# First projection woven between the modulation panels, with the modulation applied by quarters (hybrid diffusion block, fp32, one core)

## What was changed

Loads: the first eight chunks are issued at once, as before. The order of the ring is new: the first four `w_in` chunks stand at positions 16, 25, 34 and 35 of it, among the 32 chunks of the modulation. The panels are computed in the order 0, 4, 1, 5, 2, 6, 3, 7, so that each pair gives shift and scale of one quarter of the channels (`ADA_ORDER`). `streams(q)` then scales one quarter (normalisation and gain in one instruction), ScalarE adds the shift and writes the high part, and VectorE writes the low part. Wide chunks 0 to 3 are placed behind the panels 3, 5 and 7 of the new order, the last two together; chunks 4 to 7 follow as before. The squares of streams and taps go from VectorE to ScalarE, with VectorE adding them up, so that the mean squares take two matmuls and not sixteen. The taps and spectra use two PSUM banks in turn. The hyena filter work starts ahead of the first panel, and its inputs are issued ahead of the two streams. In the narrow panels ScalarE makes both PSUM copies, of which VectorE made one.

```diff
+ADA_ORDER = (0, 4, 1, 5, 2, 6, 3, 7)
+ADA_AT = (0, 4, 8, 12, 17, 21, 26, 30)
+WIDE_AT = (16, 25, 34, 35, 40, 41, 42, 43)
+EARLY_LOADS = [*range(14), 16, 14, 15, *range(17, 23), 25, 23, 24, *range(26, 32), 34, 32, 33, 35]
...
+        sq = [arena[:, 1024 * b:1024 * b + 1024].rearrange("p (s k t) -> p s k t", s=2, k=2) for b in range(5)]
+        rbc = mac[:, 0]
+        late = CONST_AT["idft"][0]
+        tsq = con[:, late:late + 2048].rearrange("p (n d c) -> p n d c", n=2, d=2)
+        tsum = [con[:, late + 2048:late + 2560], mac[:, 1]]
...
-            for s in range(RING):
-                load(0, s, w_ada[s], first=True)
-            with sp.Fori(1, T_WIDE) as i:
-                for s in range(RING):
-                    load(i, s, w_ada[i * RING + s])
-
-            with sp.Fori(0, 8) as i:
+            source = {at + q: w_ada[4 * a + q] for at, a in zip(ADA_AT, ADA_ORDER) for q in range(4)}
+            source.update({at: w_in[q] for q, at in enumerate(WIDE_AT[:4])})
+            for at in EARLY_LOADS:
+                load(at // RING, at % RING, source[at], first=at < RING)
+            for s in range(4):
+                load(T_WIDE, 4 + s, w_ada[4 * ADA_FIRST + s])
+
+            with sp.Fori(1, 8) as i:
                 for s in range(4):
                     load(i + T_WIDE, s, w_in[i * 4 + s])
                 for s in range(4):
@@ -419,15 +425,18 @@
...
-            def ada_panel(a, turn, slot0):
+            def ada_panel(a, turn, slot0, weave=None):
 
                 pe.wait_ge(ada_copied, START + a)
                 for q in range(4):
-                    chunk(turn, slot0 + q)
+                    slot = (slot0 + q) % RING
+                    chunk(turn + (slot0 + q) // RING, slot)
                     for k in range(4):
-                        last = mm(PS[32 * k:32 * k + 32, 6, :], silu_c[:, 4 * q + k, :], ring[:, slot0 + q, k, :],
+                        last = mm(PS[32 * k:32 * k + 32, 6, :], silu_c[:, 4 * q + k, :], ring[:, slot, k, :],
                                   start=q == 0, stop=q == 3, tile_position=(0, 32 * k))
                     last.then_inc(ring_out, 1)
+                    if weave:
+                        weave(q)
 
             def ada_turn(a):
 
@@ -492,15 +501,16 @@
             def filter_input(i):
                 if i == 0:
...
 
             def mean_squares():
-                for kt in range(KT):
-                    pe.wait_ge(sq_ready, kt + 1)
-                    mm(PS[:, 5, :], ones, sq[:, kt % 2], start=kt == 0, stop=kt == KT - 1).then_inc(norm_mm, 1)
+                pe.wait_ge(sq_added, 7)
+                for k in range(2):
+                    last = mm(PS[:, 0, :], ones, sq[4][:, :, k, :], start=k == 0, stop=k == 1)
...
             def filter_taps(o):
                 if o == 0:
@@ -508,67 +518,86 @@
                     pe.wait_ge(in_fw3, 16)
                 for u in range(4):
                     nt, d = u // 2, u % 2
-                    if o:
-                        pe.wait_ge(spec_copied, u + 1)
-                    mm(PS[:, u, :], fh[0:64, nt * P:(nt + 1) * P],
+                    if u >= 2:
+                        pe.wait_ge(tap_used, 4 * o + u - 1)
+                    elif o:
...
-                        last = mm(PS[:, 4, 4 * o + c:4 * o + c + 1], tsum[:, o, c * P:(c + 1) * P], ones[:, 0:1])
+                        last = mm(PS[:, 4, 4 * o + c:4 * o + c + 1], tsum[o][:, c * P:(c + 1) * P], ones[:, 0:1])
                 last.then_inc(tnorm_mm, 1)
 
+            def wide_chunk(n, turned=None):
+                i, q = n // 4, n % 4
+                slot = WIDE_AT[n] % RING
+                for k in range(4):
+                    kt = 4 * q + k
+                    if k % 2 == 0:
+                        pe.wait_ge(early_split_lo, 2 * n + k // 2 + 1)
+                    if i == 0:
+                        pe.wait_ge(both_low, 2 * (kt + 1))
+                    high, low = both_hi[kt // 8][:, kt % 8], norm_r[:, :, kt, :]
+                    for c in range(4):
+                        wh, wl = wide_hi[n % 2][:, k, c * P:(c + 1) * P], ring_r[:, slot, k, c * P:(c + 1) * P]
+                        mm(PS[:, c, :], wl, high, start=kt == 0, stop=False)
+                        mm(PS[:, c, :], wh, low, start=False, stop=False)
+                        last = mm(PS[:, c, :], wh, high, start=False, stop=kt == KT - 1)
+                    if k == 0 and turned is not None:
+                        ada_turn(turned)
+                last.then_inc(ring_out, 1)
+
+            filter_input(0)
             pe.wait_ge(silu_ready, 1)
-            for a in range(ADA_FIRST):
-                ada_panel(a, a // 2, 4 * (a % 2))
-                if a == 0:
-                    pe.wait_ge(in_con, 16)
-                ada_turn(a)
-                if a == 0:
-                    mean_squares()
-                if a in (1, 2):
-                    filter_input(a - 1)
-                if a in (3, 5):
-                    filter_taps((a - 3) // 2)
-                if a in (4, 6):
-                    filter_spectrum((a - 4) // 2)
-                if a == 6:
-                    filter_norm()
-
-
-            pe.wait_ge(spec_copied, 8)
+            ada_panel(0, 0, ADA_AT[0], weave=lambda q: filter_input(1) if q == 1 else None)
+            filter_taps(0)
+            pe.wait_ge(in_con, 16)
+            ada_turn(0)
+            filter_spectrum(0)
+            filter_taps(1)
+            mean_squares()
+            ada_panel(1, 0, ADA_AT[1])
+            filter_spectrum(1)
+            ada_turn(1)
+            ada_panel(2, 0, ADA_AT[2])
+            ada_turn(2)
+            ada_panel(3, 0, ADA_AT[3])
...
+            wide_chunk(2, turned=7)
+            wide_chunk(3)
+            ada_panel(ADA_FIRST, T_WIDE, 4)
             pe.wait_ge(tnorm_root, 1)
-            for i in range(2):
-                if i:
...
+            pe.wait_ge(kv_dve, 2)
+            pe.wait_ge(kv_act, 2)
+            wide_chunk(4)
+            wide_chunk(5, turned=ADA_FIRST)
+            wide_chunk(6)
+            wide_chunk(7)
+            ada_panel(ADA_FIRST + 1, T_WIDE + 1, 4)
 
...
-            late = CONST_AT["idft"][0]
+            act.dma_start(fin[0:64, :], filt_in).then_inc(in_filt, 16)
+            act.dma_start(fw3[0:64, :], filt_w).then_inc(in_fw3, 16)
             act.dma_start(con[:, 0:late], consts[:, 0:late]).then_inc(in_con, 16)
+            act.dma_start(win.rearrange("p d n c -> p (d n c)"), windows).then_inc(in_win, 16)
             act.dma_start(hl.rearrange("p k t -> p (k t)"), x_t).then_inc(in_x, 16)
             act.dma_start(hc.rearrange("p k t -> p (k t)"), ctx_t).then_inc(in_ctx, 16)
-            act.dma_start(fin[0:64, :], filt_in).then_inc(in_filt, 16)
-            act.dma_start(fw3[0:64, :], filt_w).then_inc(in_fw3, 16)
-            act.dma_start(win.rearrange("p d n c -> p (d n c)"), windows).then_inc(in_win, 16)
...
+            def early_copy(j):
+                ada_copy(j, 0, ADA_AT[j] + 4)
+
+            def pair_squares(j):
+
+                if j >= 4:
+                    act.wait_ge(sq_added, max(j - 4, 1))
+                f(sq[j % 4], norm_x[:, :, 2 * j:2 * j + 2, :], ACT.Square).then_inc(sq_ready, 1)
+
+            def tap_squares(o):
+                act.wait_ge(taps_ready, o + 1)
+                if o:
+                    act.wait_ge(tsum_ready, 1)
+                f(tsq, taps, ACT.Square).then_inc(tsq_ready, 1)
+
+            def spectrum_copy(o, u):
+                act.wait_ge(spec_mm, 4 * o + u + 1)
+                f(spec[:, u, o, :], PS[:, 4 + u % 2, :], ACT.Copy).then_inc(spec_copied, 1)
+
+            def shifted_high(kt):
+
+                act.wait_ge(h_scaled, 2 * (kt + 1))
+                for s, b in ((0, 1), (1, 0)):
+                    f(both_hi[kt // 8][:, kt % 8, s], norm_x[:, s, kt, :], ACT.Identity,
+                      bias=mod[:, kt, b:b + 1]).then_inc(both_high, 1)
+
+            def wide_split(n):
+
+                turn, slot = WIDE_AT[n] // RING, WIDE_AT[n] % RING
+                act.wait_ge(ring_in[slot], (turn + 1) * 16)
+                if n >= 2:
+                    act.wait_ge(ring_out, WIDE_AT[n - 2] + 1)
+                else:
+                    act.wait_ge(tap_mm, 8)
+                f(wide_hi[n % 2], ring[:, slot], ACT.Copy).then_inc(early_split_hi, 1)
+
+            filter_sin(0)
+            filter_sin(1)
+            early_copy(0)
+            act.wait_ge(in_x, 16)
+            act.wait_ge(in_ctx, 16)
+            for j in range(4):
+                pair_squares(j)
+            tap_squares(0)
+            for u in range(4):
+                pair_squares(4 + u)
+                spectrum_copy(0, u)
+            act.wait_ge(in_con, 16)
+            act.wait_ge(norm_mm, 1)
...
+            early_copy(2)
+            wide_split(0)
+            early_copy(3)
+            for kt in range(4, 8):
+                shifted_high(kt)
+            act.wait_ge(tnorm_mm, 1)
```

(224 more changed lines are left out.)

43 lines of the change are left out of this document (11 added, 32 removed).

## The program it belongs to

```python
sc, scc = silu(c), silu(c_ctx)
ml = split(sc @ w_ada + b_ada, 6)          # w_ada (2048, 12288): 24 panels of 512 columns
mc = split(scc @ w_ada + b_ada, 6)
hc = modulate(rmsnorm(x_ctx, g_mix), mc[0], mc[1])      # shift (panels 0-3), scale (panels 4-7)
hl = modulate(rmsnorm(x_lat, g_mix), ml[0], ml[1])
pc = hc @ w_in[:, :CTX_STATE_COLS]          # k, v and LRU input of the context: 1024 columns
pl = hl @ w_in                              # the same and q, hyena, gates: 10240 columns
# hyena filters: h = sin(..sin(z @ w1 + b1).. @ w2 + b2) @ w3, times a window,
# taps * rsqrt(sum(taps * taps) + EPS), then their spectrum
# ... then attention, hyena and LRU branches, merge, w_out, a 16-expert MoE, final rmsnorm
```

## The kernel as it stood

| | us |
|---|---|
| median of 3 runs | 1513.09 (1512.97 to 1514.02) |
| the profiled execution | 1513.24 |
| its span in the profile | 1511.5 |
| PE busy | 1387.9 (92%) |
| PE weight loads busy | 1003.9 (66%) |
| VectorE (DVE) busy | 756.6 (50%) |
| ScalarE (ACT) busy | 397.8 (26%) |

### Its profile

One profiled execution on the slowest core, in us unless ns is written; L12 is line 12 of the kernel. 1 busy time (PEld: TensorE's weight loads), 2 busy tenths in 40 slices (PEclk: granted clock), 3 DMA queues, 4 the chain that ended last, 5 costly groups with the idle time before them and its releaser, 6 DMA issues.

```text
span 1511.5 us, 21896 instructions
## 1 busy us (share of the span) xinstructions
PE 1387.9 (92%) x8892; PEld 1003.9 (66%) x8892; DVE 756.6 (50%) x1253; ACT 397.8 (26%) x413; POOL 0.2 (0%) x4
## 2 busy tenths in 40 slices
PE   4788999889999999999999979969999998999986
PEld 1226777768887888999999979944444443434433
DVE  1746328685666645676676756572222222313315
ACT  0114227635443233233333333230000000000001
POOL 0000000000000000000000000000000000000000
PEclk9889999999999999999999989969999999999998
DMA  9995436455555349777776775507999999999992
GB/s 373 421 364 230 192 110 252 171 220 227 223 223 200 114 162 394 273 263 276 271 273 253 272 283 193 172 23 309 421 420 422 420 421 420 421 421 420 422 421 122
DMA packets 59565, 434.16 MB, mean 287 GB/s; under 512 B 6624, under 2 KB 6688, under 8 KB 7456
## 3 DMA queue, kind: packets, MB, share of 16 engines
q1 hardware_dynamic: 58176, 421.55, 70.0%
q10 hardware_dynamic: 1312, 11.50, 1.8%
HBM read 430.93 MB, written 2.10 MB: 286 GB/s over the span
## 4 chain that ended last, share of the span: by engine, by line
PE 78%; DVE 9%; DMA 8%; ACT 3%; issue 2%; SPq 0%; ACTq 0%; DVEq 0%
PE ps L417 76%; DMA ring<-w_exp 5%; DMA norm_x<-ctx_t 2%; DMA lru_m<-w_exp 2%; DVE norm_x L1190 1%; DVE ring_r L1240 1%; DVE kvx L1715 1%; ACT arena L986 0%; PE ps L615 0%; DVE kvx L1739 0%; PE ps L437 0%; DVE arena L1328 0%; DVE arena L1316 0%; DVE arena L1313 0%; DVE arena L1322 0%
## 5 line engine op out<-in xcount | busy, mean ns | idle before, releaser
L417 PE MATMUL ps<-norm_x_r,ring_r 128*128 128x256 f32 x1408 | 407.1, 289 | 22.9 <-DVE proj L1423 14.4
L417 PEld LDWEIGHTS ps<-norm_x_r,ring_r 128*128 128x128 f32 x1408 | 272.4, 193 | 27.5 <-DVE proj L1423 16.1
L417 PE MATMUL ps<-norm_x_r,arena_r 128*128 128x256 f32 (+1 forms) x1120 | 236.5, 290 | 0.0
L417 PEld LDWEIGHTS ps<-norm_x_r,arena_r 128*128 128x128 f32 x1120 | 184.3, 192 | 2.5
L1470 DVE TENSOR_TENSOR ring_r<-ring,arena_r 128x2048 fp32r<-128x2048 f32 x52 | 118.9, 2289 | 120.7 <-ACT arena_r L1056 96.6
L417 PE MATMUL ps<-norm_x_r,spare_r 128*128 128x256 f32 x736 | 139.9, 283 | 0.0
L417 PE MATMUL ps<-ring,arena 128*64 128x512 f32 x512 | 116.0, 597 | 6.5 <-ACT arena L1130 5.3
L1056 ACT ACTIVATE arena_r<-ring 128x2048 fp32r<-128x2048 f32 x42 | 80.2, 1912 | 152.8 <-PE ps L417 145.6
L417 PEld LDWEIGHTS ps<-norm_x_r,spare_r 128*128 128x128 f32 x736 | 116.8, 191 | 0.6 <-issue 0.5
L417 PE MATMUL ps<-arena_r,proj_r 128*128 128x256 f32 (+1 forms) x576 | 108.5, 297 | 4.8 <-DVE kvx L1715 4.8
L417 PEld LDWEIGHTS ps<-arena_r,proj_r 128*128 128x128 f32 x576 | 86.0, 192 | 27.2 <-issue 19.5
(11 more groups left out here) (287 smaller groups left out, 2127.8 us busy)
## 6 DMA issues: line engine op xcount, KB each, us to landing
ring<-w_exp SPq DMA_DIRECT2D x128, 1024.0 KB, 21.0
ring<-w_in SPq DMA_DIRECT2D x80, 1024.0 KB, 4.9
ring<-w_ada SPq DMA_DIRECT2D x72, 1024.0 KB, 9.5
norm_x<-w_exp SPq DMA_DIRECT2D x32, 1024.0 KB, 18.7
ring<-w_br SPq DMA_DIRECT2D x16, 1024.0 KB, 4.8
ring<-w_out SPq DMA_DIRECT2D x16, 1024.0 KB, 4.8
con<-w_exp SPq DMA_DIRECT2D x16, 1024.0 KB, 19.6
lru_m<-w_exp SPq DMA_DIRECT2D x16, 1024.0 KB, 21.5
```

Of the source, the lines that this page charges most:

```text
L417: return pe.matmul(o, l, r, start=start, stop=stop, **kw)
```

## Measured

The kernel needs nearly the same time, 0.16% less.

| | before | changed |
|---|---|---|
| median of 20 runs each, us | 1514.53 (1512.61 to 1515.17) | 1512.30 (1505.02 to 1515.55) |
| span of the profiled execution | 1511.5 | 1511.1 |

The ratio is 0.9984, 95% interval 0.9977 to 0.9992: 2.2 us less, clear of the noise but only 0.15% of the time, where 37 us were forecast.

What follows compares the result with a forecast made beforehand. Transfers bound the kernel until about 110 us, then PE alone. Panel 7 at 107 us plus 71 us gives 178 against 223 us: 45 us at most, less about 8; forecast 1476 us, between 1465 and 1492.

Steps and rivals of the forecast that it cites:

- The step that the transfers run through until about 107 us and panel 7 ends with them: Early stage: the same 36 chunks and inputs must land, panel 7's last chunk is the 35th, so it ends about 107 us.
- The term of 71 us for the work behind panel 7: Wide stage behind panel 7: chunks 2 and 3 (21.8 us), a panel (5.9 us), chunks 4 to 7 (43.6 us).
- The allowance of 8 us for held slots and a low clock behind gaps: Early stage: about 8 us, an estimate, taken off the gain for slots held while transfers want them and PE's low clock.
- 45 less 8: Early stage: gain of at most 45 us (178 us against 223 us), less the allowance of about 8 us.
- That the PSUM copies of the narrow stage lie beside the path: Narrow stage: moving its PSUM copies, like the squares and fused scaling, was held to lie beside the path.
- That later stages shift as a whole: After the early stage: later stages move as a whole, the MoE stream with them, as its loads wait for slots.
- The way to the other side: Woven stage: waits keep PE at half clock, four early chunks cost 22 us each, 44 us more; 1520 us; slower 0.03.

## Looking back

### Why the prediction was wrong

**Main cause.** The change gains about 19 us by 320 us, and 17.1 us of that are lost in the merge loop, some 350 us later, in code that it did not touch. The new early stage has fewer TensorE instructions (6794 recorded rows ahead of the loop, 6849 before), so the loop begins elsewhere. In the kernel before, its instructions are loaded once and stay; in the changed kernel nine blocks of 16 KB are loaded in each of its second and third turns, where before there were none. At each of the two returns TensorE stands about 2.6 and 3.1 us (2.1 and 3.0 us at the second), and its granted clock, 1.00 (2.4 GHz) until it stood, is at 0.50 (1.2 GHz) for 10.2 us. Each return costs 8.3 to 8.8 us. With 54 idle semaphore increments at the head of TensorE's program, which put the loop back to within one row of its old place, the changed kernel took 1496.7 us instead of 1512.3 us, without a stand or a fall of the clock there. In the kernel before, 200 of them and nothing else raised the time from 1513.6 us to 1540.4 us, 17.7 us of that at the two returns.

By the Trainium skill, "Runtime: NRT & Kernel Launch", section "Instruction fetch mechanics", TensorE's instruction memory holds 2048 instructions, is refilled in blocks of 256, and a taken branch to a target outside the current window of two pages forces a fetch before execution goes on. The 16 KB packets and the stands at the returns agree with that. The window of two pages does not: in the kernel before, the branch back over 1593 rows fetched nothing. By the Trainium skill, "TensorE: Matmul & The Clock Gate", section "What's actually happening", the low clock is the resting state, which activity lifts; here the low stretch begins in a stand, which agrees.

The loop has 1593 recorded rows. In the kernel before, the 27 blocks loaded from 198 us up to the loop's first return come 257 recorded rows apart on average. With 256 rows to a block the loop touches seven blocks or eight, depending on where it begins. A shift by 55 rows towards the head and one by 200 away from it both brought the reloads, which fits a start in the first 55 rows of a block in the kernel before. An estimate from the loads says the same. Counted on by 256 from the load at row 5794, the kernel before begins the loop 31 rows into a block; counted on from the load at row 6560, the changed kernel begins it 22 rows ahead of the next. The nine loads of a turn would then be eight blocks of the loop and one that follows it. That the eighth block is what breaks it is worked out from the rows and was not measured by itself: no run steps the loop's start across the edge.

**The sum.** 37 us were forecast. The early stage brought 10.2 us, 27 less than that; the narrow stage brought 8.9 us that the forecast had at nothing; the returns of the loop, also at nothing, took 17.1 us.

**The step that the transfers run through until about 107 us and panel 7 ends with them.** This failed most. Panel 7 ended at 145.3 us. The transfers did not run through: 33.01 MB landed in 110 us instead of 42.39 MB. Loads wait in one queue for slots, and the change put some loads ahead of others whose slots were free earlier. With the loads in the order of their use, in the kernel with the 54 increments, the wide stage ran 9.2 us earlier and the whole took 6.5 us less (1490.2 us). The second part is the start. The context landed at 39.7 us, 27.7 us before, as the streams were issued behind the filter's inputs and the windows. With the streams issued first it landed 22.2 us after its issue and not 35.5, but the filter's inputs then came late and the kernel took 5.6 us more. With four of the eight first weight chunks held back until the streams had landed, again with the 54 increments, the wide stage ran 8.2 us earlier and the whole took 8.6 us less (1488.1 us). The two were not run together, so it is open whether their gains add. What is left of the 38 us, some 20 us if they do, was not taken apart. Moving panels 1 and 2 ahead of the mean squares did not help (3.1 us slower), and TensorE then waited 8.8 us for a split weight chunk; that points at the chain of squares, scaling and splitting, and is not shown.

**The term of 71 us for the work behind panel 7** held: 212.7 - 145.3 = 67.4 us.

**The allowance of 8 us for held slots and a low clock behind gaps** was the mis-sized term. The wide stage ended 10.2 us earlier, not 45 less 8; the allowance should have been 35 us.

**That the PSUM copies of the narrow stage lie beside the path** was wrong, to the change's favour. In the kernel with the 54 increments, one copy put back on VectorE cost 8.8 us. TensorE had waited 14.4 us for the copy that stood behind VectorE's recurrent branch.

**That later stages shift as a whole** was wrong: 18.8 us of lead became 1.7 us at the two returns of the merge loop. With the loop back in place it held: the lead was 15.6 us ahead of the loop and 16.6 us at the end, the MoE included.

**The way to the other side,** a low clock that doubles the wide chunks: the mean granted clock of the first 100 us fell from 0.91 to 0.81, but a wide chunk among the panels took 11.7 us (114.89 to 126.57 us, four transposes included), not 22. Up to 150 us only 2 us of the low clock fell on wide chunks (141.3 to 143.5 us), the rest on the panels, the filter work and gaps.

### What to carry to other kernels

When a change alters the number of instructions ahead of a long loop, compare the instruction queue in the two traces before reading anything else into the time. A loop that just stays in instruction memory can be reloaded after the change, and here that cost 17.1 us of the 19 us won. Compare the traces point by point, not by their ends; here a total of 2 us hid gains of 10 and 9 us and a loss of 17 us. And where loads wait for slots in one queue, put them in the order in which the slots come free.

### What the runs showed of the hardware

- A loop of 1593 recorded TensorE rows ran its second and third turn without an instruction load in one position, and with nine loads in each turn 55 rows away from it. The cost was 8.3 to 9.2 us for each return: two stands of 2 to 4 us, and 10.2 us of the clock at its lower level, which began in the first stand.
- Increments of a semaphore on TensorE are not free: 200 of them put the wide stage back by 9.4 us, 54 by 3.0 us.
- The single times of the changed kernel lie 10.5 us apart, those of the kernel before 2.6 us. The shortest of them, 1505.02 us, has the highest mean granted clock, 0.968 against 0.958 to 0.965. Why it varies was not looked into.
